# Sample attention with the queries stationary, softmax along a row, forget rows made early and page numbers read ahead

**Trace summary.** One profiled execution on the slowest core, in us unless ns is written; L12 is line 12 of the kernel. 1 busy time (PEld: TensorE's weight loads), 2 busy tenths in 40 slices (PEclk: granted clock), 3 DMA queues, 4 the chain that ended last, 5 costly groups with the idle time before them and its releaser, 6 DMA issues.

```text
span 1162.9 us, 22590 instructions
## 1 busy us (share of the span) xinstructions
PE 1098.0 (94%) x9007; PEld 1015.9 (87%) x9007; DVE 510.5 (44%) x998; ACT 359.6 (31%) x636; POOL 69.4 (6%) x111
## 2 busy tenths in 40 slices
PE   3999989798999998889999899999999999999998
PEld 2777757666679998879999799999999999999998
DVE  3345880466653233322323564455445555432121
ACT  7335522445542111211121623422222222212121
POOL 3400010111003000000000000000000000000000
PEclk7999999999999898888877999999999999999999
DMA  7547793434607665666556243223333233033330
GB/s 202 180 152 274 269 329 121 121 127 164 235 9 248 227 211 163 202 208 204 193 184 191 70 127 90 73 73 91 90 90 89 73 90 90 18 101 96 109 95 30
DMA packets 150417, 165.90 MB, mean 143 GB/s; under 512 B 9728, under 2 KB 114576, under 8 KB 149712
## 3 DMA queue, kind: packets, MB, share of 16 engines
q1 hardware_dynamic: 141552, 145.44, 39.3%
q10 hardware_dynamic: 5952, 14.78, 3.7%
q0 software_dynamic: 2848, 4.78, 1.3%
HBM read 158.26 MB, written 40.14 MB: 171 GB/s over the span
## 4 chain that ended last, share of the span: by engine, by line
PE 73%; DVE 8%; ACT 6%; SPq 6%; issue 3%; DMA 3%; ACTq 0%; DVEq 0%
PE bank L1098 36%; PE bank L1143 8%; PE bank L1222 6%; PE bank L1320 5%; PE bank L1312 4%; PE bank L1397 3%; ACT buffer L640 2%; SPq L340 2%; DMA buffer<-in_cache_k_fox 2%; DVE buffer L915 2%; PE bank L1335 2%; SPq L368 2%; DVE wqkv_split L778 1%; DMA buffer<-in_x_prompt 1%; SPq L373 1%
## 5 line engine op out<-in xcount | busy, mean ns | idle before, releaser
L1098 PE MATMUL bank<-x_split,w_split 128*128 128x272 f32 x2064 | 259.9, 288 | 0.6 <-DVE w_split L888 0.6
L1098 PEld LDWEIGHTS bank<-x_split,w_split 128*128 128x128 f32 x2064 | 259.6, 189 | 0.8 <-DVE w_split L888 0.8
L1222 PE MATMUL bank<-x_split,w_split 128*128 128x272 f32 x720 | 150.8, 338 | 12.4 <-ACT buffer L620 12.4
L1143 PE MATMUL bank<-wqkv_split,x_split 128*128 128x512 f32 x576 | 140.2, 401 | 10.8 <-DVE wqkv_split L778 10.8
L1143 PEld LDWEIGHTS bank<-wqkv_split,x_split 128*128 128x128 f32 x576 | 108.2, 190 | 38.7 <-issue 14.4
L1222 PEld LDWEIGHTS bank<-x_split,w_split 128*128 128x128 f32 x720 | 115.2, 216 | 29.3 <-issue 14.9
L1098 PE MATMUL bank<-h_split,wd_split 128*128 128x272 f32 x1056 | 134.1, 288 | 0.0
L1098 PEld LDWEIGHTS bank<-h_split,wd_split 128*128 128x128 f32 x1056 | 132.8, 188 | 0.1
L1320 PEld LDWEIGHTS bank<-buffer,buffer 128*128 128x128 f32 x960 | 132.8, 211 | 0.0
L1320 PE MATMUL bank<-buffer,buffer 128*128 (+1 forms) x960 | 127.5, 260 | 0.0
L888 DVE TENSOR_TENSOR w_split<-buffer,w_split 128x1024 fp32r<-128x1024 f32 x75 | 91.7, 1223 | 67.5 <-ACT w_split L589 65.3
(11 more groups left out here) (203 smaller groups left out, 1098.8 us busy)
## 6 DMA issues: line engine op xcount, KB each, us to landing
buffer<-in_cache_k_fox SPq DMA_DIRECT2D x64, 256.0 KB, 3.0
buffer<-in_cache_v_fox SPq DMA_DIRECT2D x64, 256.0 KB
buffer<-in_w_in SPq DMA_DIRECT2D x12, 1024.0 KB, 5.7
buffer<-in_w_down SPq DMA_DIRECT2D x16, 704.0 KB, 4.7
buffer<-in_w_gate SPq DMA_DIRECT2D x22, 512.0 KB
buffer<-in_w_up SPq DMA_DIRECT2D x22, 512.0 KB
buffer<-in_state_k_dsw SPq DMA_DIRECT2D x40, 256.0 KB, 3.4
buffer<-in_state_v_dsw SPq DMA_DIRECT2D x40, 256.0 KB
```

Of the source, the lines that this page charges most:

```text
L1098: x = mm(banks[hf][:, 0:HALF], w(a, e), src[:, b, k, hf * HALF:(hf + 1) * HALF], start=(first and n == 0 and e == 0), stop=(last and n == ...
L1143: x = mm(bank[t][:, :], x_tile(a, 4 * kh + k, t), WQs[:, kh, b, k, :], start=(kh == 0 and n == 0 and k == 0), stop=(kh == 1 and n == 2 and ...
L1222: x = mm(bank[e][:, 0:HALF], WS[:, s, a, k * 128:(k + 1) * 128], X2[:, b, k, hf * HALF:(hf + 1) * HALF], start=(m % 24 == 0), stop=(m % 24 ...
```

**Timings so far.**

| | us |
|---|---|
| median of 3 runs | 1160.61 |
| lowest, highest | 1158.5, 1166.6 |
| profiled execution | 1164.56 |
| its span | 1162.9 |
| PE busy | 1098.0 (94%) |
| DVE busy | 510.5 (44%) |
| ACT busy | 359.6 (31%) |
| POOL busy | 69.4 (6%) |
| mean granted clock of TensorE | 0.946 |

**Task.**

```python
# fox, sample: per head, P = 1024 past keys, T = 4 new ones
c = cumsum(concat([lp, lf_new]))                     # log forget gates of the pages, then of the new tokens
s = einsum('bqhd,bkhd->bhqk', q, k_all) * SCALE
s = s + c[:, :, P:, None] - c[:, :, None, :]
p = softmax(where(mask, s, -inf))
out = einsum('bhqk,bkhd->bqhd', p, v_all)
# dsw, sample: windows (128,1), (512,4), (2048,16) over 1024 state rows and the 4 new ones,
# three softmaxes whose outputs are weighed by their denominators
```

**Modification.**

- Sample attention has 13 chunks, eight pages and five windows; the 4 new keys are no chunk. Their keys come from Ks, which POOL copies from kT in the prompt stage, and their scores are eight small matmuls with chunk 8.
- scores has the 8 query columns stationary, in four 32-column strips, and 128 keys moving. The result has queries on partitions and keys along the free axis: bank 3 or 4, four chunks each. Key transposes now use two banks instead of three.
- DVE adds the bias and takes the row maximum in one instruction per group of up to 512 keys (group, then row_max). ACT makes exp with the row maximum as bias and the row sum as a by-product, one for fox (1028 columns) and one for dsw (644) (probs_of). The transposes, broadcasts and sums of maxima on PE are gone.
- The probabilities are now transposed on PE, in four groups, and copied to PT by ACT and DVE in turn (probs_T). outputs uses PT, and adds eight matmuls for the new keys.
- The forget bias must be a row per head: page_prefix makes it as rows (nine fp32 matmuls with 512 columns and two small ones), ACT stores them in DRAM, and POOL loads each head's row to 4 partitions (fox_rows, eight DMAs per batch), for batches 0 and 1 before the stage, and for batch b + 1 when the last gate block of batch b - 1 has been multiplied. page_sums is two reductions.
- SP reads the 8 page numbers of batch b + 1 and issues its first three key pages before the values of batch b. The zero-padded chunks and their memsets are gone.
- The loops over batches are written out on all engines.

The diff, cut to its core; lines that are only taken away stand in the functions above, and unchanged lines are shown where they help:

```diff
...
+            def all_values(b, page):
+                for n in range(NPG):
+                    sp.dma_start(Vf[:, n, :], page_of(cv_v, page[n])).then_inc(vf_in, 16)
+                sp.dma_start(Vn[0][0:DS], vfs_v[b]).then_inc(vn_in, 16)
+                sp.dma_start(Vn[1][0:DS], vds_v[b, PAST - DS:PAST]).then_inc(vn_in, 16)
+                for d in range(NDW):
+                    sp.dma_start(Vd[:, d, :], window(sv_v, b, d)).then_inc(vd_in, 16)
+            def gate_weights(b):
                 sp.wait_ge(wl_ok, GP + b)
...
+            gate_weights(0)
+            page = page_regs(1)
+            for ch in range(NKF):
+                key(ch, page_of(ck_v, page[ch]))
+            sp.wait_ge(kt_ps, NPG + 1)
+            key(NPG + 4, window(sk_v, 0, 4))
+            all_values(0, page0)
+            for b in range(1, DB):
+                for ch in range(NKF, NPG):
+                    sp.wait_ge(kt_ps, NALL * b + ch - NKF + 1)
+                    key(ch, page_of(ck_v, page[ch]))
+                for d in range(4):
+                    sp.wait_ge(kt_ps, NALL * (b - 1) + NPG + (d if d else 4) + 1)
+                    key(NPG + d, window(sk_v, b, d))
+                gate_weights(b)
+                if b < DB - 1:
+                    following = page_regs(b + 1)
+                    for ch, user in ((2, 5), (0, 6), (1, 7)):
+                        sp.wait_ge(kt_ps, NALL * b + user + 1)
+                        key(ch, page_of(ck_v, following[ch]))
+                sp.wait_ge(kt_ps, NALL * b + NPG + 1)
+                key(NPG + 4, window(sk_v, b, 4))
+                sp.wait_ge(so_ps, 2 * b)
+                all_values(b, page)
+                page = following
             for m in range(8):
...
+            pool.wait_ge(nc_st, 16)
+            nc.gpsimd.tensor_copy(Ks.rearrange("p k c t -> p (k c) t"), kT[:, :, TP:T]).then_inc(Qs_ok, 1)
...
+            pool.wait_ge(s_mx, 2 * NST)
+            def fox_rows(b):
+                for h in range(H):
+                    at = 32 * (h // 2) + 4 * (h % 2)
+                    pool.dma_start(Fb[at:at + DS, b % 2], page_rows[b * H + h:b * H + h + 1].to_broadcast([DS, SF])).then_inc(fb_in[b % 2], 16)
+            pool.wait_ge(ncs_st, 32)
+            pool.dma_start(dswb, dsw_rows).then_inc(dsw_in, 16)
+            nc.gpsimd.memset(Fb, 0.0).then_inc(z_init, 1)
+            pool.wait_ge(z_init, 5)
...
+                if GP < n <= GP + DB - 2:
+                    pool.wait_ge(nm_ok, 2 * (n - GP) - 1)
+                    fox_rows(n - GP + 1)
...
                 nc.scalar.copy(negcT[0:8], bank[6][0:8, :]).then_inc(cT_sb, 1)
                 act.wait_ge(cT_sb, 1)
                 act.dma_start(negc_rows, negcT[0:8]).then_inc(nc_st, 16)
+                act.wait_ge(cc_ps, 1)
+                nc.scalar.copy(ncs[0:64, 0:512], bank[5][0:64, :]).then_inc(cc_ok, 1)
+                nc.scalar.copy(ncs[0:64, 512:1024], bank[7][0:64, :]).then_inc(cc_ok, 1)
+                nc.scalar.copy(ncn[0:64], bank[6][0:64, 0:DS]).then_inc(cc_ok, 1)
+                act.wait_ge(cc_ok, 3)
+                act.dma_start(page_rows[:, 0:NPG * PAGE], ncs[0:64]).then_inc(ncs_st, 16)
+                act.dma_start(page_rows[:, NPG * PAGE:SF], ncn[0:64]).then_inc(ncs_st, 16)
...
+            def probs_of(b, k):
+                act.wait_ge(nm_ok, 2 * b + k + 1)
+                cols = S1[:, 0:SF] if k == 0 else S1[:, DNEW:SCOLS]
+                nc.scalar.activation(cols, cols, ACT.Exp, bias=mneg[:, k:k + 1], accum_out=rsum[:, k:k + 1]).then_inc((ef_ok, ed_ok)[k], 1)
...
                     for ch in chs:
                         if not last:
                             keysT(b + 1, ch)
+                keys_next(0)
+                probs_of(b, 1)
+                probs_T(b, 0)
+                keys_next(2)
+                probs_T(b, 2)
+                keys_next(4)
+                gate(GP + 1 + b, 0, 7)
+                keys_next(6, 8)
+                if not last:
+                    probs_of(b + 1, 0)
                 w_hi(GP + 2 + b, 1 - s, gates=True)
+                keys_next(10, 12)
+                gate(GP + 1 + b, 1, 2)
             gate(GP, 0, 7)
...
+                for e in range(2):
+                    V.reduce_sum(lfc[:, e].rearrange("p b h -> p (b h)"), lfall[:, 0:4 + 4 * e].rearrange("p c b h -> p (b h) c"), AX.X).then_inc(lp_ok, 1)
             dve.wait_ge(c_in, 16)
...
+            def biased(cols, scores, bias, e):
+                V.tensor_tensor_reduce(S1[:, cols], scores, bias, 1.0, NEG, ALU.add, ALU.max, mxs[:, e:e + 1]).then_inc(s1_ok, 1)
+            def fox_bias(b, par, first=False):
+                dve.wait_ge(fb_in[par], 64 * (b - par) + 128)
+                if not first:
+                    dve.wait_ge(pT_ps, 4 * b)
+                new = Fb[:, par, NPG * PAGE:SF]
+                V.tensor_tensor(new, new, fmask, ALU.add).then_inc(fm_ok, 1)
+            def group(b, par, g):
+                dve.wait_ge(sc_ps, 4 * b + g + 1)
+                if g < 2:
+                    biased(slice(512 * g, 512 * g + 512), bank[3 + g][:, :], Fb[:, par, 512 * g:512 * g + 512], g)
+                elif g == 2:
+                    dve.wait_ge(fm_ok, b + 1)
+                    biased(slice(FNEW, FNEW + DS), bank[3][:, 0:DS], Fb[:, par, NPG * PAGE:SF], 2)
+                    biased(slice(DNEW, DNEW + DS + 128), bank[3][:, 32:32 + DS + 128], dswb[:, 0:DS + 128], 3)
+                else:
+                    biased(slice(DNEW + DS + 128, SCOLS), bank[4][:, :], dswb[:, DS + 128:SD], 4)
+            def row_max(b, k):
+                dve.wait_ge(s1_ok, 5 * b + 4 + k)
+                V.reduce_max(mrow[:, k:k + 1], mxs[:, 3 * k:3 + 2 * k], AX.X).then_inc(mx_ok, 1)
+                dve.wait_ge(mx_ok, 2 * b + k + 1)
+                V.tensor_scalar(mneg[:, k:k + 1], mrow[:, k:k + 1], -1.0, None, ALU.mult).then_inc(nm_ok, 1)
...
                         if not last:
                             keysT(b + 1, ch)
                 keys_next(1)
...
+                probs_T(b, 1)
+                if not last:
+                    keysT(b + 1, 3)
+                probs_T(b, 3)
+                dve.wait_ge(ed_ok, b + 1)
+                V.reciprocal(ri, rsum).then_inc(ri_ok, 1)
+                if not last:
+                    fox_bias(b + 1, 1 - s)
                 keys_next(5)
+                if not last:
+                    group(b + 1, 1 - s, 0)
                 keys_next(7)
                 dve.wait_ge(so_ps, 2 * b + 2)
                 dve.wait_ge(ri_ok, b + 1)
                 for k in range(2):
+                    i = V.tensor_scalar(onr[:, k, :], bank[6][:, 128 * k:128 * k + 128], ri[:, k:k + 1], None, ALU.mult)
                 i.then_inc(on_ok, 1)
...
                 for k in range(2):
                     for j in range(2):
                         V.tensor_copy(AT[64 * j:64 * j + 64, k, :, ds(TP + b * DS, DS)], own(k, j)).then_inc(sat_ok, 1)
+                if not last:
+                    group(b + 1, 1 - s, 2)
+                    row_max(b + 1, 0)
...
+                    row_max(b + 1, 1)
+            dve.wait_ge(dsw_in, 16)
+            fox_bias(0, 0, first=True)
             for ch in range(1, NALL, 2):
                 keysT(0, ch)
...
             def page_prefix():
+                pe.wait_ge(lp_ok, 3)
                 pe.wait_ge(ln_in, 16)
+                pe.wait_ge(cT_sb, 1)
+                flat = lambda a: a.rearrange("p b h -> p (b h)")
+                before = ntri[:, 768:896].rearrange("p (a n) -> p a n", a=1).to_broadcast([128, 4, 128])
+                for g in range(2):
+                    out = bank[5 + 2 * g][0:64, :]
+                    if g:
+                        mm(out.rearrange("p (a n) -> p a n", a=4), flat(lfc[:, 0]), before, start=True, stop=False)
+                    for j in range(4):
+                        mm(out, flat(lfall[:, 4 * g + j]), ntri[:, 384 - 128 * j:896 - 128 * j], start=(g == 0 and j == 0), stop=(j == 3))
+                mm(bank[6][0:64, 0:DS], flat(lfc[:, 1]), ntri[:, 768:768 + DS], start=True, stop=False)
+                mm(bank[6][0:64, 0:DS], flat(lfall[:, NPG]), ntri[:, 384:384 + DS], start=False, stop=True).then_inc(cc_ps, 1)
             pe.wait_ge(lp_ok, 1)
             pe.wait_ge(lf_ok, 3)
             for j in range(4):
...
+            def scores(b, ch, first=False):
+                g = ch // 4 if ch < NPG else 2 if ch == NPG else 3
+                if ch in (0, 4, NPG, NPG + 1):
+                    if g >= 2 or not first:
+                        pe.wait_ge(s1_ok, 5 * b + (-1, 0, 1, 2)[g])
+                pe.wait_ge(kt_v if ch % 2 else kt_a, (6 if ch % 2 else 7) * b + ch // 2 + 1)
+                at = (32 + DS if ch == NPG else 128 * (ch - NPG - 1)) if ch >= NPG else 128 * (ch % 4)
+                k = 0 if ch < NPG else 1
                 for c in range(NPAIR):
```

(40 more changed lines are left out.)

321 lines of the change are left out of this document (120 added, 201 removed).

**Predicted.** PE was taken to hold most of the chain, with SP's queue third. Stage 15.4 + 7 x 28.2 + 12.5 = 225.3 us, was 297.8; with +6.8, -65.7, giving 1095 against the median, range 1068 to 1128.

**After the run.** The edit saved 4.9% of the run time.

| | before | after |
|---|---|---|
| median of the runs shown | 1160.4 us (1158.5 to 1166.6) | 1104.13 us (1100.61 to 1109.9) |
| ratio | | 0.951, 95% interval [0.9481, 0.9538] |
| profiled execution | span 1162.9 | 1102.8, span 1101.1 |
| mean granted clock | 0.946 | 0.974 |

The account below looks back on a forecast made before the run.

Parts of the forecast that it names:

- stage starts later: Before sample attention: page_prefix adds 6.1 us and the Ks copy on POOL 0.7, so the stage starts 6.8 later.
- work of a batch on PE: PE in one batch: transposes, gates, scores, probabilities, outputs and rows sum to 21.2 us, plus 0.5 for changing form.
- stop at chunk 10: PE stands 3.0 us each batch while ACT does exp and w_hi before the copy of chunk 10; bounds 2 to 4.
- forget rows: DVE's fox_bias waits for POOL's eight row loads, delaying the copy of chunk 5: 1.4 us a batch.
- page keys: With three page slots in the key ring, chunks 3 to 7 arrive just late: 0.6 us a batch (0 to 3).
- clock and rest: PE's slower granted clock after the stop: half of today's 3.0, so 1.5 us a batch (0 to 3).
- first loop: First key loop: 12.5 us, plus 1.5 for batch 0's rows and 1.4 for the last window chunk: 15.4, was 22.9.
- rival D: Scores don't get cheaper in the new form: batch 35.8 us, 1148; chance 0.08 shared with A between 33 and 37.
- change between whole array and strips: PE switching between whole-array and strip form costs 0.5 us a batch (0 to 1.5), which no row showed.
- rival A: Forget rows land late: at 12.1 us the batch is 36.3, 1152; chance 0.03 at no gain, 0.03 slower.
- rival B: Transfers bound the batch at 30.9 us, 1114; chance 0.20 together with mild A.
- rival C: ACT stall hidden or short and clock stays at 2.4 GHz: batch 23.7 us, 1063; chance 0.18.

Follow-up runs that it names:

- e4: Changed kernel with the four score matmuls of each 128-key chunk issued twice; 1117.16 us, ratio 0.9624 to the kernel before.
- e8: Changed kernel with eight extra forget-row loads on POOL ahead of the real eight from batch 2 on; 1139.93 us, ratio 0.9835 to the kernel before.
- e1: Changed kernel with SP issuing batch 0's gate weights ahead of its four window key loads; 1104.75 us, ratio 0.9518 to the kernel before.
- e2: Changed kernel with ScalarE's w_hi and chunk 10 copy moved ahead of the next batch's fox exp; 1108.01 us, ratio 0.9532 to the kernel before.
- e14: e12 with three window values ahead of page key 3, two behind page key 7, and two page values ahead of the last window key; 1081.77 us.
- e10: e2 with SP reading page numbers while it waits for key buffers, and page values issued after the page outputs alone; 1101.67 us.
- e12: e2 with SP reordered: window values behind page keys 3 to 7, four page values each side of the last window key; 1111.57 us.
- e9: Kernel before with only SP's reading ahead added (page numbers and three key pages before the values), attention unchanged; 1138.04 us, ratio 0.9856.

**Why the prediction was right, step by step.**

| term | forecast | measured | from |
|---|---|---|---|
| stage starts later | 6.8 | 6.4 | windows |
| page_prefix | 8.1 | 8.05 | PE, 184.13 to 192.18 |
| work of a batch on PE | 21.7 | 24.04 | PE's rows of the batch at 457.80, at full clock |
| stop at chunk 10 | 3.0 | 2.33 | changed kernel |
| forget rows | 1.4 | 0 | no wait of DVE in the seven batches |
| page keys | 0.6 | 0.5 | 3.8 in all |
| clock and rest | 1.5 | 1.1 | 28.05 less the above |
| batch | 28.2 | 28.05 | |
| first loop | 15.4 | 21.64 | windows |
| last batch | 12.5 | 13.13 | windows |

**The batch.** The mechanism held: the score products, the reading ahead and the stop were right in place and nearly in size, and rival D is out (0.055 a product, e4). That the sum was right to 0.15 was luck, because misses of both signs met. The work was 2.3 short; stop, forget rows, keys and clock were 2.5 over in all. Start to start, PE's rows of the batch from 457.80 to 484.75 give:

| group | forecast | measured |
|---|---|---|
| 48 gates | 6.7 | 8.45 |
| key transposes | 5.9 | 5.11 |
| scores, with the new keys | 3.2 | 4.49 |
| transposes of the probabilities | 1.7 | 1.97 |
| outputs | 3.4 | 3.74 |
| rows | 0.3 | 0.28 |
| change between whole array and strips | 0.5 | in the rows above |

The step that was mis-sized is the cost that comes once per group, for which the forecast had 0.5 with a bound of 1.5. The scores cost 0.11 more than their products in twelve of 13 chunks. The gates were priced at 0.139 each, from a group of eight, and that price roughly fits the group of twelve (1.59); but three take 0.55, two take 0.43. Two gates took 0.34 in the kernel before, and the forecast put that excess on the transposes (0.45 a chunk, where the rows have 0.39). Which part of the gates' extra is owed to the strips behind them no run shows. The clock's term holds: a mean of 0.96 over 28 us is 0.08 x 28 = 2.2 us at 1.2 GHz, which does half the work, so 1.1.

**Forget rows.** The step took a landing of about 4, between two small rows, 2.9 and 5.0. The changed kernel's median is 2.7, and with the last issue 5.6 into the batch (490.32 after 484.75) that is 8.3; DVE comes there 8.3 to 9.9 into a batch. So no wait in the seven batches, and 0 to 1.6 of slack. e8 shows that the term was rightly feared: it starts from little and costs more than its length. (By the forecast's own rule rival A gives the gain back from a landing of 13.4, not 13.7.)

**The first loop** is the largest miss, 6.2. The batches, the later start and the rest took 2.3 of it back, which leaves the 3.9 between the profiled executions. PE is busy for 18.14 us of the 21.64, where the forecast had 12.5 of work and 2.9 of waits. A mean clock of 0.84 is 6.9 us at 1.2 GHz, 3.5 lost, and the forecast had no clock term here. That leaves 14.7 of work, 2.2 more than forecast, by the same extra per group as in the batches. The waits of PE are 3.5 and at another place than forecast (DVE did wait 2.54 for the rows of batch 0, but not on PE's path): the gate weights of batch 0 stand behind four window keys on SP, their high half ahead of key copies on ScalarE, their low half on DVE against POOL's multiplications:

```profile
361.50 1.04 ACT L628 CAST w_split<-buffer 128x1024 fp32r<-128x1024 f32 x1 [3.79 <-DMA buffer<-in_w_in]
362.57 1.73 DVE L941 TENSOR_TENSOR w_split<-buffer,w_split 128x1024 fp32r<-128x1024 f32 x1 [3.58 <-ACT w_split L628]
363.08 0.66 PE L1401 MATMUL bank<-buffer,buffer 128*128 128x128 f32 x4 [1.89 <-ACT buffer L709]
```

PE stands 1.89 and then 1.38, and the clock falls behind it. e1 showed that the place of the gate weights on SP is not enough to mend it.

**The period and the rivals.** The forecast took the transfers as hidden (22.5 under a period of 28.2), rival B as 0.20 likely, and rival C (stop away, P = 23.7) as a gain of its own. e2 shows what was wrong with C: taking the stop away brings key waits of the same size. e14 shows what was wrong with B: not the sum of the transfers, but which transfer stands ahead of a page key. SP's reads alone were not it either: e10 and e12 move them out of the way and take 28.6 and 29.2. B and C are one thing, and in these runs a batch near 25 came only with ScalarE's order and SP's both mended; e14's SP order with ScalarE's old order was not run.

**Open.** Why the granted clock fell in some batches and not in others after the same stop. After PE's idle 2.33 from about 395 the clock went down, and in the batch at 479 it did not. In e9 (the second block) it fell with PE busy all the time, while the chunks had one gate each:

```profile
395.00:398.00 3.00, 0.67 (x13) 0.43 (x5) 1.35 (x2) 2.52 (x4) 0.00 (x0) 1.00 0.98 358
398.00:401.00 3.00, 3.00 (x28) 1.96 (x25) 0.29 (x1) 0.58 (x1) 0.00 (x0) 0.67 1.05 392
...
479.00:482.00 3.00, 0.67 (x11) 0.38 (x7) 1.35 (x2) 2.58 (x4) 0.00 (x0) 1.00 1.03 365
482.00:485.00 3.00, 3.00 (x38) 1.90 (x37) 0.47 (x2) 0.97 (x2) 0.01 (x1) 1.00 1.03 389
```
```profile
526.00:529.00 3.00, 3.00 (x29) 3.00 (x29) 0.69 (x1) 0.58 (x1) 0.00 (x0) 1.00 0.95 358
...
532.00:535.00 3.00, 3.00 (x16) 3.00 (x15) 0.00 (x0) 0.01 (x1) 0.00 (x0) 0.50 1.09 362
```

So a stop is not needed for the fall: e14, without the stop, kept 1.00 over all seven batches, and e9, also without one, did not. No run was made for it.

**What to carry to other kernels.**

When a stop is taken off the busiest engine, ask which transfers it gave time to: buffers that are refilled just in time (here 4 us from free to wanted) pay for every byte that stands ahead of them in the queue. Put bulk transfers with distant due times into the stretches where the queue is empty, a few at a time, and look for both a full and an empty stretch in the same period (1.06 and 0.00 here) before calling a kernel bound by its transfers. Two changes that relieve different limits of one loop are to be judged together: 3.2 and 2.4 us a batch alone, 9.2 together.

**What was unexpected of the hardware.**

- Small products in column strips cost 0.055 us each although all use the same rows; 0.11 comes once when a whole-array product follows (0.33 a group), and not when the same strips go on (0.23).
- A DVE instruction with two inputs in SBUF took 4.61 us instead of 1.23 while POOL ran seven multiplications one behind the other. In all twelve profiles of the new form it ended 1.2 us before the seventh did, so POOL's whole row of work stood ahead of it.
- Rows loaded from POOL's queue landed 4.8 us after their last issue in one batch of e8, in a stretch at a DMA share of 0.7, where the median of that kernel's rows is 2.8.
- A stop of 2.33 us was followed by a lower clock in some batches and not in others, and in e9 the clock fell from 1.00 to 0.50 with no stop at all, as shown above.
